# A hybrid encoder layer on eight cores: row loads, key rows and a low split in another order, and products without use in two gaps of TensorE

**Profile.** How to read it: one execution, slowest core, us unless ns; L and a number is a source line. 1 busy time by engine, 2 the same in 40 slices (tenths; PEclk the granted TensorE clock), 3 DMA queues, 4 the chain that set the end, 5 groups by cost and what they waited for, 6 DMA issues and landing times.

```text
span 735.6 us, 12381 instructions; the slowest of 8 cores (724.7 to 735.6 us)
## 1 busy us (share of the span) xinstructions
PE 693.4 (94%) x5075; PEld 667.0 (91%) x5075; DVE 468.2 (64%) x944; ACT 272.9 (37%) x438; POOL 32.7 (4%) x55
## 2 busy tenths in 40 slices
PE   3799999999999999999899999899799999999994
PEld 3799999999999999998788888789699999999993
DVE  6768676757666872465676887585845555664435
ACT  4454151514151515243343334344543344333320
POOL 1100000000000000020210000000000000000003
PEclk9999999999999999999999999999799999999997
DMA  8862222222223112317777646855156555445401
GB/s 211 221 200 65 65 80 65 83 62 72 62 68 109 29 48 71 102 46 210 159 135 152 136 97 120 227 184 172 61 172 230 182 189 200 175 172 172 173 1 59
DMA packets 67576, 92.64 MB, mean 126 GB/s; under 512 B 34400, under 2 KB 57208, under 8 KB 61632
## 3 DMA queue, kind: packets, MB, share of 16 engines
q1 hardware_dynamic: 65248, 84.69, 40.8%
q10 hardware_dynamic: 2272, 7.16, 3.4%
HBM read 76.72 MB, written 13.15 MB: 122 GB/s over the span
## 4 chain that ended last, share of the span: by engine, by line
PE 80%; DVE 8%; DMA 4%; SPq 3%; ACT 3%; issue 2%; POOL 0%; POOLq 0%; ACTq 0%; DVEq 0%
PE psum L853 21%; PE psum L854 21%; PE psum L855 21%; PE psum L1018 5%; SPq L535 2%; DMA w_raw<-in_w_ch 2%; PE psum L934 2%; DMA wv_raw<-in_w_tok 2%; PE psum L822 2%; PE psum L999 1%; PE psum L1000 1%; PE psum L900 1%; PE psum L917 1%; DMA kB<-c_lo_rows 1%; DVE cv L1629 1%
## 5 line engine op out<-in xcount | busy, mean ns | idle before, releaser
L1979 DVE TENSOR_TENSOR s_lo<-s_raw,s_hi 128x2048 fp32r<-128x2048 f32 x37 | 84.8, 2292 | 73.6 <-ACT s_hi L1486 73.4
L1486 ACT ACTIVATE s_hi<-s_raw 128x2048 fp32r<-128x2048 f32 x35 | 67.0, 1915 | 113.8 <-PE psum L855 113.8
L853 PE MATMUL psum<-h_hi,s_hi 128*128 128x264 f32 x352 | 101.2, 287 | 0.0
L854 PE MATMUL psum<-h_lo,s_hi 128*128 128x264 f32 x352 | 101.0, 287 | 0.0
L855 PE MATMUL psum<-h_hi,s_lo 128*128 128x264 f32 x352 | 100.5, 286 | 0.0
L853 PE MATMUL psum<-hT_hi,wx_hi 128*128 128x256 f32 (+1 forms) x320 | 94.6, 296 | 0.4 <-DVE wx_lo L1594 0.3
L854 PE MATMUL psum<-hT_lo,wx_hi 128*128 128x256 f32 (+1 forms) x320 | 92.8, 290 | 0.0
L855 PE MATMUL psum<-hT_hi,wx_lo 128*128 128x256 f32 (+1 forms) x320 | 92.7, 290 | 0.0
L853 PE MATMUL psum<-hT_hi,wk_hi 128*128 128x256 f32 (+2 forms) x248 | 74.3, 300 | 1.6 <-DVE wk_lo L1594 1.6
L855 PE MATMUL psum<-hT_hi,wk_lo 128*128 128x256 f32 (+2 forms) x248 | 72.5, 292 | 0.0
L854 PE MATMUL psum<-hT_lo,wk_hi 128*128 128x256 f32 (+2 forms) x248 | 72.5, 292 | 0.0
(11 more groups left out here) (289 smaller groups left out, 1540.5 us busy)
## 6 DMA issues: line engine op xcount, KB each, us to landing
s_raw<-in_w_stream SPq DMA_DIRECT2D x37, 1024.0 KB, 5.0
xb<-in_x_win ACTq DMA_DIRECT2D x13, 512.0 KB, 3.9
w_raw<-in_w_ch SPq DMA_DIRECT2D x10, 512.0 KB, 4.1
kB<-k_hi_ch SPq DMA_DIRECT2D x6, 592.0 KB
kA<-k_hi_ch SPq DMA_DIRECT2D x6, 592.0 KB, 8.1
kA<-k_lo_ch SPq DMA_DIRECT2D x6, 592.0 KB, 10.5
v_heads<-v_stage SPq DMA_DIRECT2D x16, 192.0 KB, 2.3
k_hi_ch<-kst_hi SPq DMA_DIRECT2D x8, 384.0 KB, 2.6
```

Source lines behind the costliest of these rows:

```text
L853: pe.matmul(out, lhs[0], rhs[0], start=first, stop=False)
L854: pe.matmul(out, lhs[0], rhs[1], start=False, stop=False)
L1486: a.activation(s_hi[u % HR][:, :, :], s_raw[u % RR][:, :, :], ACT.Copy).then_inc(s_hi_done, 1)
L1979: v.tensor_tensor(s_lo[u % HR][:, :, :], s_raw[u % RR][:, :, :], raw_view(s_hi[u % HR][:, :, :]), ALU.subtract).then_inc(s_lo_done, 1)
```

**Starting point.**

| | us |
|---|---|
| three runs, median | 734.55 (734.15, 734.55, 804.15) |
| profiled execution, its own time | 737.39 |
| span of its slowest core (core 1) | 735.6 |
| spans of the eight cores | 724.7, 735.6, 732.9, 726.8, 731.9, 726.7, 726.7, 730.9 |
| PE busy | 693.4 (94%) |
| DVE busy | 468.2 (64%) |
| ACT busy | 272.9 (37%) |

**Task.**

```python
def token_mixers(h, ...):
    proj = jnp.einsum('bld,de->ble', h, w_in)
    u, q, k, v, f_raw, z, xbc, dt_raw = jnp.split(proj, SPLIT_POINTS, axis=-1)
    y_pool, pool_new = pool_mixer(u, ...)
...
    o = fox_attend(q, k, v, c_q, c_k, ...)
...
    y_ssd, h_last = ssd_scan(xs, dt, a, bm, cm, h0, ...)
    mixed = jnp.concatenate([y_pool, o.astype(f32), y_ssd], axis=-1).astype(h.dtype)
    return jnp.einsum('ble,ed->bld', mixed, w_out), new_state

def run_trunk(x, ...):
    h = layer_norm(x, ln_in_g, ln_in_b)
...
        h = layer_norm(ALPHA * h + y, ln_mix_g[l], ln_mix_b[l])
        h = layer_norm(ALPHA * h + swiglu(h, w_gate[l], w_up[l], w_down[l]), ln_ffn_g[l], ln_ffn_b[l])
```

**Patch.** The identity is the first of ScalarE's four small loads and no longer the third. The third tile of rows is loaded behind weight units 3 to 7 and no longer ahead of them; the fourth tile is issued after group 2 and no longer after group 0, and the moments and norms of both tiles stand later in VectorE's order. In the own slab the key rows of head 0 are loaded behind the last weights and the decay rows' stores. TensorE gets three products of zeros ahead of the first moments and three behind them, and four products of constants in the middle norm. VectorE's low split of streamed unit HR + 2 stands between the two first parts of the middle norm and no longer behind them all.

```diff
--- before.py
+++ after.py
@@ -611,9 +611,9 @@
         x_load(1)
         for n in range(3):
             w_load(sp, n)
-        x_load(2)
         for n in range(3, 8):
             w_load(sp, n)
+        x_load(2)
         for dst, src in ((cw, t["conv_w"]), (cbias, t["conv_b"])):
             sp.dma_start(dst[:], src).then_inc(consts_in, 16)
         for n in range(8, PREFIX_UNITS):
@@ -664,7 +664,6 @@
                 if s == OWN:
                     if (kind, i) == ("ko", 2):
                         head_queries(sp, 0)
-                        head_keys(sp, 0)
                     for u in LOAD_AFTER.get((kind, i), []):
                         w_load(sp, WUNIT[u])
                     if (kind, i) == ("v", 14):
@@ -680,6 +679,7 @@
                         sp.wait_ge(c_rows, 2)
                         sp.dma_start(c_hi_rows, raw_view(cT_hi[0:KB * FH, :])).then_inc(c_out, 16)
                         sp.dma_start(c_lo_rows, cT_lo[0:KB * FH, :]).then_inc(c_out, 16)
+                        head_keys(sp, 0)
                         head_decays(sp, 0)
                         head_load(sp, 0)
                     if (kind, i) == ("x", 6):
@@ -826,8 +826,17 @@
             tile = TPS * s + j
             return pe.transpose(bank(BLOCK_BANK[s][b])[:, j * P:(j + 1) * P], xb[:, tile % 3, b * P:(b + 1) * P], ident)
 
+        def warm(n):
+
+            for _ in range(n):
+                pe.matmul(bank(2)[:, 0:SSD_W], state[0][:, 0:P], state[0][:, :], start=True, stop=True)
+
         def first_transposes():
 
+            pe.wait_ge(zeros_done, 2)
+            warm(3)
+            pe.wait_ge(moments, 1)
+            warm(3)
             pe.wait_ge(ident_in, 64)
             pe.transpose(bank(0)[:, 0:2 * KT], norm_rows[:, :], ident[0:2 * KT, 0:2 * KT]).then_inc(norm_rows_tr, 1)
             for j, b in [(j, b) for j in range(TPS) for b in range(KT - 1)] + [(j, KT - 1) for j in range(TPS)]:
@@ -1127,6 +1136,11 @@
             mm = pe.matmul(bank(6 + u)[0:OWN8, :], pick[0:DEC, :], xb[0:DEC, H_SLOT[2], u * 512:(u + 1) * 512], start=True, stop=True)
         mm.then_inc(h8_mm, 1)
 
+        def keep_busy(b, n):
+
+            for _ in range(n):
+                pe.matmul(bank(b)[:, 0:3 * P], ident, square[:, 0:3, :].rearrange("p n c -> p (n c)"), start=True, stop=True)
+
         def z_rows(b, done, zb, sem_full):
 
             pe.wait_ge(done, b + 1)
@@ -1162,6 +1176,7 @@
                 z_rows(b - 1, y_copy, z_bank, z_full)
         pe.wait_ge(z_add, 6)
         z_rows(KT - 1, y_copy, z_bank, z_full)
+        keep_busy(0, 4)
 
         pe.wait_ge(z_add, 3 * len(Z_PARTS))
         def h2_transpose(j, b):
@@ -1346,9 +1361,9 @@
                 if b in BLOCK_ACT[s]:
                     a.activation(h0[s][:, b if s == 0 else b % 5, :], src, ACT.Identity, scale=scale, bias=bias).then_inc(block_act, 1)
 
+        act.dma_start(ident, t["c_square"][:, 0, :]).then_inc(ident_in, 16)
         for n, name in enumerate(("ln_in_g", "ln_in_b")):
             act.dma_start(norm_rows[n * KT:(n + 1) * KT, :], t[name].rearrange("(b p) -> b p", p=P)).then_inc(ident_in, 16)
-        act.dma_start(ident, t["c_square"][:, 0, :]).then_inc(ident_in, 16)
         act.dma_start(real[:, :], t["c_real"]).then_inc(ident_in, 16)
         act.wait_ge(zeros_done, 2)
         a.activation(idle_act[:, :], zero[:, :], ACT.Copy)
@@ -1361,8 +1376,8 @@
                 group(s, kind, i)
                 if s == 0 and pos + 4 < PREFIX_UNITS:
                     w_high(pos + 4)
-                if s == 0 and pos in (0, 5):
-                    next_rows(3 if pos == 0 else 4)
+                if s == 0 and pos in (2, 5):
+                    next_rows(3 if pos == 2 else 4)
                 if s == 0 and pos in (6, 7):
                     block_high(1, BLOCK_HALVES[pos - 6])
                 if s == 0 and pos == 7:
@@ -1792,9 +1807,7 @@
         for n in range(1, 4):
             w_low(n)
         for s in range(SLABS):
-            if s == 0:
-                norm_moments(TPS)
-            elif s < OWN:
+            if 0 < s < OWN:
                 norm_a(TPS * (s + 1))
             for pos, (kind, i) in enumerate(slab_groups(s)):
                 group_low(s, kind, i)
@@ -1803,17 +1816,19 @@
                 if s and pos == 2:
                     prefix_weights(s - 1)
                     prefix_x(s - 1, 0)
-                if s == 0 and pos == 0:
+                if s == 0 and pos == 3:
+                    norm_moments(TPS)
+                if s == 0 and pos == 4:
                     plain_norm(TPS)
                     norm_moments(TPS + 1)
-                elif s < OWN and pos == 0:
+                if 0 < s < OWN and pos == 0:
                     norm_b(TPS * (s + 1))
                     norm_a(TPS * (s + 1) + 1)
                 if s and pos == 4:
                     prefix_x(s - 1, 1)
-                if s == 0 and pos == 3:
+                if s == 0 and pos == 5:
                     plain_norm(TPS + 1)
-                elif s < OWN and pos == 3:
+                if 0 < s < OWN and pos == 3:
                     norm_b(TPS * (s + 1) + 1)
                     if s == OWN - 1:
                         norm_a(SAMPLE_T)
@@ -2032,6 +2047,8 @@
 
         dve.wait_ge(h8_done, 1)
         for u in range(2):
+            if u:
+                stream_low(HR + 2)
             dve.wait_ge(z_full, Z_PARTS[u][2])
             for j in MID_ORDER:
                 z_add_part(j, u)
@@ -2050,7 +2067,6 @@
         x = rows_of_h(j)
         dve.wait_ge(rstd3, 3)
         v.tensor_scalar(x, x, mv[0:out_rows(j), j, 0:1], rstd[0:out_rows(j), j:j + 1], ALU.subtract, ALU.mult).then_inc(n3, 1)
-        stream_low(HR + 2)
         for n, b in enumerate(H2_ORDER):
             dve.wait_ge(block_hi, BLOCKS + n + 1)
             if b not in H2_ACT:
```

**After the run.** New time over old: 0.9898, so faster.

The changed kernel took 726.06 us (median of 7 runs) against 735.43 us for the kernel before (7 runs). The ratio is 0.9898, 95% interval 0.987 to 0.9927: about 1% faster, inside the 2% called the same. The profiled execution took 727.74 us; its cores span 722.9, 719.4, 718.6, 723.9, 721.2, 725.9, 717.3 and 722.2 us.

What follows compares the result with a forecast made beforehand. The prediction took TensorE to bound the kernel (busy 94% of the span), the slowest core setting the time. Terms of 5, 2.5 and 0.5 us sum to 8, taken as 7: 727.5 us, range 722 to 734.

Steps and rivals of the forecast that it cites:

- another core at the end: End of the kernel: other cores wait less at the front and one may set the end, so 7 us instead of 8.
- The front: Start of the kernel: removing TensorE's 3.89 us wait for value weights and about 1.5 us of half-paced products saves 5 us.
- The zero products: First microseconds: they give about nothing, as VectorE is busy 4.86 of 5.00 us and the second group waits for its split.
- The own slab: Last slab: last weights land earlier without 592 KB of key rows, TensorE's wait was 1.06 us; counted 0.5 us.
- The next wait in the prediction's account: Own slab: key rows and decays land later, ahead of the score products; part of the 0.5 us count.
- The middle norm: Middle norm: four constant products fill about 1.3 us of TensorE's 3.16 us standing; counted 2.5 us.
- either case: Middle norm: clock holds, up to 5 us saved, or falls all the same, under 1 us; each given half.
- The low split: Middle norm: if the clock falls all the same, moving VectorE's 2.27 us low split ahead saves under 1 us.
- The way to a slower kernel: Second block: later rows delay their norm, transposes wait 4 to 5 us, clock falls there, middle norm gains nothing: 736 us.

**Why the prediction was right, and which of its steps were not.**

The forecast was 727.5 us, range 722 to 734, and a change within 2%; measured were 726.06 us and a ratio of 0.9898. The main cause is three separate parts, each worth 2.5 to 2.9 us on the mean of the eight cores, 7.9 us together of the 8.1 between the two profiled executions: row loads moved behind the value weights, key rows moved behind the last weights, and products that keep TensorE busy in the middle norm. With these three put back and all else of the change kept, the kernel took 0.9997 (0.9975 to 1.0019) of the time before. That the total came out is in part luck. The terms were 5, 2.5 and 0.5 us, 8 in all, less 1 us for another core at the end; on the mean core they measured 2.9, 2.5 and 2.5 us, so the front was counted 2.1 us too high and the own slab 2 us too low.

- **The front: mechanism right, size too high for the mean core.** The front is the stretch up to the second slab, where TensorE had waited for the value weights. The prediction took a 3.89 us wait and a half-paced group from the slowest core and counted 5 us. That core gained 6.3 us in this stage, the mean core 2.9 us, and cores 0 and 3, which had waited 0.5 and 1.9 us, nothing. That other cores wait less was a mis-reading: cores 4 and 7 had waited 4.03 and 4.80 us. With the row loads alone put back, the front of the mean core went from 52.6 to 55.4 us. The split of the weights began 6.8 us earlier on core 1 (24.84 us against 31.61), and not the 4 us that two loads of 512 KB were counted for; but on the mean of the eight cores it began 4.5 us earlier (25.3 us against 29.8), which bears the 4 us out, and on core 1 the first x product came 1.7 us earlier too, which the place of the row loads does not explain. The prediction did take 1 us off, as another core might then set the end. The load that moved on ScalarE's queue belongs in this sum as much as the one on SyncE's: the Trainium skill, page "DMA: Bandwidth & Descriptors", section "Issuing engines are not separate DMA queues", says that transfers started by different engines run on the same 16 DMA engines and interleave. The trace agrees as far as it goes: with the rows early, the DMA share of the kernel before was 0.98 from 25 to 30 us, while ScalarE's row load, issued at 21.47 us, was on its way beside SyncE's value weights. Which of the two row loads matters more was not tried.

- **The zero products: right.** These are the six products ahead of the first transposes. It was said that they give about nothing because VectorE sets the pace of the first group. Without them the front took 52.6 us, as with them. Nor do they keep the clock: on core 1 the granted clock was 0.66 from 15 to 20 us all the same. They have a cost that was not seen: where the first moments are late, the second three run at half pace, 4.2 us in place of 2.2, and the first transposes start behind them (core 5, at 12.7 us). It did not move the mean.

- **The own slab: the failed step.** This is the last slab, where the key rows of the first head were moved behind the last weights. The prediction counted 0.5 us, from TensorE's wait of 1.06 us on the slowest core, less something for key rows that land later. The stage gave 2.5 us on the mean core, 1.8 us on core 1 and 3.9 us on core 4. Two things were mis-read. The row of one core stood for all: the mean core waited 1.5 us for the last low half, and core 4 2.93 us, and after the change no core waits for it. And TensorE's own wait is not all that the late weights cost: VectorE does the convolution taps only behind their low half, and the maxima of the score products wait for the taps; TensorE's longest wait for a maximum there fell from 1.15 to 0.35 us on core 4 and from 1.06 to 0.45 us on the mean. The two together are 2.1 of the 2.5 us. The next wait in the prediction's account, for key and decay rows, did not come: the first score products ran without waiting for them. With the key rows put back alone, the stage went from 60.5 to 63.4 us.

- **The middle norm: mechanism right, the sum's 2.5 us met, by a mixture and not by either case.** Here four products without use fill TensorE's wait ahead of the transposes back. The prediction gave 5 us if the clock held and under 1 us if it fell, each half. Neither came pure. The four products fill 2.6 us and not 1.3, so that 0.58 us of idle time was left and not 1.9. The clock then held on three cores (granted clock 1.00 from 505 to 525 us on cores 1, 6 and 7) and fell for a part of the stretch on five (0.83 to 0.91), where before it had fallen on all (0.66 to 0.77 over the 20 or 22 us around the norm). On the three cores the stage gained 3.6 to 4.3 us, and on the five 0.3 to 2.8 us; the mean is 2.5 us. Without the products alone it was 14.7 us long, with them 12.0. The step that was mis-sized is the fill, about 0.33 us a product in the prediction and 0.69 in the trace. The Trainium skill, page "FP8 and Floating Point Precision", section "TensorE Precision Notes", says that true float32 goes through the array in four passes. The trace agrees: the four products of 384 columns took 2.75 us together, 0.69 us each with the drain of the last, and an estimate from the four passes, 4 x 384 columns at 2.4 GHz, is 0.64 us.

- **The low split: half right.** VectorE's low split of one unit of streamed weights was moved ahead of the end of the middle norm. It was called worth under 1 us, for the case that the clock falls; where it fell for longest it was worth nothing. For the case that it holds, the text said that VectorE would then set the pace, and did not put the split into that account. Put back alone, the stage was 1.3 us longer, of which 0.7 us is TensorE standing for the first gate product; the rest goes with a clock that fell on eight cores in that execution and on five in the other.

- **The way to a slower kernel: there, but small.** It was feared that the later rows would make the second block's transposes wait 4 to 5 us. They waited 0.7 us on all eight cores, and 0.9 us of the front's gain of 3.6 us at that point was given back there; the clock stayed at 1.00.

What is left open: the changed kernel was not timed again beside its parts, and the zero products, the identity's place and the split may hold a few tenths of a microsecond that these runs do not separate. And the slowest core of a run is often one whose clock fell somewhere in the heads or the output projection. In the profiled run of the changed kernel it was core 5, where late streamed weights made TensorE wait 1.88 us and the granted clock was 0.81 from 485 to 490 us. No run here tried to remove that.

**What to carry to other kernels.**

Where cores do not wait for each other, read a wait on every core and not on the slowest alone: the same wait was 0.5 to 4.8 us long on eight cores of one run, and the change took it from all. A part that was sized from one core (0.5 us of the own slab) measured five times that on the mean. In a queue of loads, what matters is what stands in front of the transfer that the next wait ends on; moving two loads of 512 KB behind it gave 2.9 us, net of the 0.7 us that the readers of the moved rows then waited. Filling an idle gap of TensorE with products without use does not shorten the gap; what it gave here, 2.7 us, is the pace of the work behind it, and only as far as the clock then held. Where TensorE's work got faster, the engine that feeds it became the limit: the 2.3 us split on VectorE, free before, then cost 0.7 us.

**What the runs showed of the hardware.**

- With a gap of 3.16 us ahead of the transposes the clock went to its lower level in the gap or right behind it, on all eight cores in each of three kernels (before, without the middle products, and with three parts put back). With the gap filled to 0.58 us it still fell on five of eight cores of the changed kernel, for a shorter time, and only while the transposes were running or right behind them (on core 5 at 518.8 us, where they start at 513.6). In the three other kernels with the same fill and the split in its new place it fell on seven, six and eight of eight cores, so on 26 of 32 in all. Less idle time made the fall shorter (granted clock 0.83 to 0.91 over 20 us, in place of 0.66 to 0.77) and somewhat rarer, and did not rule it out.
- The first x products of core 1 of the kernel before ran at half pitch (0.21 us) up to 20.1 us and at full pitch (0.12 us) from there:

```profile
19.49 0.41 PE L853 MATMUL psum<-hT_hi,wx_hi 128*128 128x256 f32 x1
19.70 0.41 PE L854 MATMUL psum<-hT_lo,wx_hi 128*128 128x256 f32 x1
19.92 0.37 PE L855 MATMUL psum<-hT_hi,wx_lo 128*128 128x256 f32 x1
20.12 0.28 PE L853 MATMUL psum<-hT_hi,wx_hi 128*128 128x256 f32 x1
20.24 0.28 PE L854 MATMUL psum<-hT_lo,wx_hi 128*128 128x256 f32 x1
```

  The trace's first record of that core's clock is at 20.10 us. The view of that stretch, 15 to 20 us, gives 1.00 all the same; that stands there for want of a record and is no reading, so at the start of a kernel the pitch of the products is the better witness. On core 0 of the kernel without zero products, where the first record is at 13.6 us, the first x product is at 13.71 us and the pitch is 0.12 us.
